# Moving work across the seam between an input product and an output product

## The chip, the cores and the metric

One core of a Trainium2 chip. The metric is device time in microseconds (us); of the kernel before, three runs gave a median of 2229.59 us.

## The reference, cut to what matters

Two transformer blocks over 256 rows of width 2048, all float32. The change acts in the first block, between its input product and its output product:

```python
mod = jax.nn.silu(c) @ w_ada[l] + b_ada[l]          # modulation, six parts of 2048
...
proj = h @ w_in[l]
...
o_sb = stick_breaking_attention(q_sb, k_sb, v_sb)    # 8 heads
...
o_ds = dsa_attention(q_ds, k_ds, v_ds, q_ix, k_ix, w_ix * idx_scale)  # 8 heads
merged = jnp.concatenate([rmsnorm(o_sb, sb_norm_g[l]), rmsnorm(o_ds, dsa_norm_g[l])], axis=-1)
x = x + g1 * (merged @ w_out[l])

# stick breaking, per 128 query rows
z = jnp.einsum('bqhd,bkhd->bhqk', qb, kb).astype(jnp.float32) * scale
log_1m = jnp.where(strict, jax.nn.log_sigmoid(-z), 0.0)
suffix = lax.cumsum(log_1m, axis=key_axis, reverse=True) - log_1m
w = jnp.where(strict, jnp.exp(jax.nn.log_sigmoid(z) + suffix), 0.0)
outs.append(jnp.einsum('bhqk,bkhd->bqhd', w.astype(vb.dtype), vb))
```

## The kernel before

Every float32 product is done in three TensorE terms: ScalarE copies a weight tile of 128x1024 to a rounded high part (`hi`, WHI), VectorE subtracts it for the low part (`lo`, WLO), and the activations are split the same way (HH, HLO). Weights come through a ring of four raw slots, and the split parts through a ring of four half slots; a half slot is one group of three terms on TensorE. The input product runs in chunks of eight half slots, with attention work hooked to numbered half slots (`at(t, ...)`); number 88 and later come behind its last product. The output product (`kout` with `w_out`) takes the rows of the sparse attention first (k tiles 8 to 15), because the stick-breaking attention is finished beside them: its steps are hooked to half slot i by `pe_go`, `act_go` and `dve_go`, each behind that half slot's own work on that engine. Between the two products stand `ds_norm` and `ds_scale` (the norm of the sparse outputs), `sb_z_*` (the stick-breaking scores, four pairs of heads), and `ds_turn` (four turns of the sparse outputs by TensorE, each evicted by VectorE). `ada_mac` sums the modulation on VectorE, and `ada_reduce` and `ada_out` close one part of it.

Of the kernel before, what the change touches and what calls it, by code (L numbers as in the profile page):

```python
# [61 lines left out]
GR = 1024  # L62
# [31 lines left out]
def build_program(nc, x, c, positions, w_ada, b_ada, norm1_g, w_in, sb_norm_g, dsa_norm_g, w_out, norm2_g,  # L94
# [6 lines left out]
    with ctx:  # L101
# [82 lines left out]
        class Tally:  # L184
# [9 lines left out]
            def at(self, name):  # L194
                return self.n.get(name, 0)
# [42 lines left out]
        place, g, cc = {}, 0, 0  # L238
# [1148 lines left out]
        def sb_z_pe(pe, hp):  # L1387

            if hp == 0:
                pe.wait_ge(S("t1_out"), len(TURN_AT))  # L1390
                pe.wait_ge(S("sm_lg"), 16)
                pe.wait_ge(S("sm_pt_out"), 8)
            elif hp == 1:
                pe.wait_ge(S("sm_o_out"), 8)
                pe.wait_ge(S("ada_out"), 8)
            elif hp == 2:
                pe.wait_ge(S("ev_act"), WEV1)
                pe.wait_ge(S("ev_dve"), WEV1)
            for a in range(2):
                h = 2 * hp + a  # L1400
                pe.matmul(PS[:, SB_Z[hp] + a, 0:T], b1(0, KSB + h * P), B1[:, 0:2, QSB + h * P:QSB + (h + 1) * P],
                          start=True, stop=True)
                mm = pe.matmul(PS[:, SB_Z[hp] + a, T:384], b1(1, KSB + h * P), b1(1, QSB + h * P), start=True, stop=True)
            mm.then_inc(S("sb_z"), 1)

        def sb_suffix_pe(pe, hp):

            pe.wait_ge(S("sb_sp"), hp + 1)
            if hp < 2:
                pe.wait_ge(S("ds_turned"), 2 * hp + 2)  # L1410
            else:
                pe.wait_ge(S("sb_arg"), hp - 1)
            for a in range(2):
                o = PS[:, SB_S[hp] + a, :]
                sp_ = SBE[hp][:, 384 * a:384 * (a + 1)]
                pe.matmul(o[:, 0:384], CST[:, C_U:C_U + P], sp_, start=True, stop=False)
                mm = pe.matmul(o[:, P:T], ones, sp_[:, T:384], start=False, stop=True)
            mm.then_inc(S("sb_suf"), 1)
# [80 lines left out]
        def stick_breaking_start(eng, who, tally):  # L1499


            if who == "act":
                for hp in range(2):
                    sb_exp_act(eng, hp)
            elif who == "pe":
                ds_norm(eng, who, tally)
                for hp in range(4):
                    sb_z_pe(eng, hp)
                for k in range(4):
                    ds_turn(eng, who, k)  # L1510
                eng.wait_ge(S("sb_zm"), 4)
            else:
                sb_z_dve(eng, 0)
                sb_z_dve(eng, 1)
                sb_z_dve(eng, 2)
                ds_turn(eng, who, 0)
                sb_z_dve(eng, 3)
                for k in range(1, 4):
                    ds_turn(eng, who, k)


        RL = TAIL1[:, 0:2048].rearrange("p (r n) -> p r n", r=2)
# [88 lines left out]
                    + [two(c0 + 2 * i * P) for i0 in (0, 2) for c0 in (QSB, KSB) for i in (i0, i0 + 1)])  # L1611

        TURN_AT = [30, 31, 32, 33, 34, 48, 49, 50, 51, 52, 54, 55, 66, 67, 73, 74, 80, 81]
        REDUCE_AT = {4: 37, 5: 61, 6: 75, 7: 88}
        GATE_PE = 70

        def reduce1(pe, u):
# [46 lines left out]
        def block1_beside(eng, who, tally, chain=None):  # L1664


            todo = {}

            def at(t, fn):
                todo.setdefault(t, []).append(fn)  # L1670

            pe, act, dve = who == "pe", who == "act", who == "dve"
            if act:
                at(27, lambda e: head_out(e, 2))
                for pc in first_pieces[3:]:
                    at(8 * pc.cn + 11, lambda e, pc=pc: first_out(e, pc, 2 * (pc.g0 + 4)))
            if pe or act:
                for k, t in enumerate(TURN_AT):
                    at(t if pe else t + 3, lambda e, k=k: turn1(e, who, k))
                at(GATE_PE if pe else GATE_PE + 3, lambda e: gate_row_out(e, who, 0))  # L1680
            for gi in range(len(IXG)):
                t = 35 + 2 * gi
                if pe:
                    at(t, lambda e, gi=gi: ix_pe(e, gi))
                elif act:
                    at(t + 3, lambda e, gi=gi: ix_act(e, gi))
                else:
                    for part in range(2):
                        at(t + 4 + part, lambda e, gi=gi, part=part: ix_dve(e, gi, part, chain))
            if dve:  # L1690
                at(29, lambda e: rope_first(e, "ix", chain))
                at(48, lambda e: rope_first(e, "ds", chain))
                for k in range(10):
                    at(51 + max(k - 1, 0), lambda e, k=k: topk_step(e, chain, k))
                for m, t in enumerate(MAC_AT):
                    if t > 23:
                        at(t, lambda e, m=m: ada_mac(e, *mac_of(m)))
            for u, t in REDUCE_AT.items():
                if pe:
                    at(t, lambda e, u=u: reduce1(e, u))  # L1700
                elif dve:
                    at(t + 3, lambda e, u=u: ada_out(e, u))

            steps = softmax_steps(eng, who, dsa_jobs(), tally, chain, banks=(4, 5, 6))
            offs = {"pe": (0, 4, 7), "dve": (3, 5, 10), "act": (4, 7, None)}[who]
            if act:
                at(88, lambda e: ds_norm(e, who, tally))
            elif dve:
                at(89, lambda e: (ds_norm(e, who, tally, chain), ds_scale(e)))
            for i in range(8):  # L1710
                for z, off in enumerate(offs):
                    if off is not None:
                        at(57 + 3 * i + off, lambda e, i=i, z=z: steps[z](i))
            return todo
# [7 lines left out]
        def stick_breaking_rest(eng, who, tally, chain=None):  # L1722
# [21 lines left out]
                    op.then_inc(S("m1_act" if who == "act" else "m1_dve"), 1)  # L1744

            def pe_go(i):
                if i in (3, 4):
                    for hp in (2 * i - 6, 2 * i - 5):
                        sb_suffix_pe(eng, hp)
                elif i == 5:  # L1750
                    for hp in range(4):
                        sb_o_pe(eng, hp)
                elif i == 7:
                    rms(eng, who, parts(), [1024] * 2, tally, chain)
                    eng.wait_ge(S("on_act"), 1)
                    eng.wait_ge(S("on_dve"), 1)
                    for k in range(4):
                        norm_turn(k)

            def act_go(i, weight):  # L1760
                if i in (1, 2):
                    sb_exp_act(eng, i + 1)
                elif i == 3:
                    for hp in range(4):
                        sb_ln_act(eng, hp)
                elif i == 5:
                    for hp in range(4):
                        sb_w_act(eng, hp)
                elif i == 7:
                    eng.wait_ge(S("sb_out"), 4)  # L1770
                    rms(eng, who, parts(), [1024] * 2, tally, chain)
                    weight(8)
                    weight(9)
                    eng.wait_ge(S("rm_r"), tally.at("rm"))
                    eng.activation(b1(0, QSB, 1024), b1(0, QSB, 1024), ACT.Copy, scale=ST[:, 24:25])\
                       .then_inc(S("on_act"), 1)
                    for k in range(4):
                        norm_turn(k)
                    eng.wait_ge(S("m1_act"), 2)
                    eng.wait_ge(S("m1_dve"), 2)  # L1780

            def dve_go(i, weight):
                if i == 3:
                    for hp in range(4):
                        sb_soft_dve(eng, hp)
                elif i in (4, 5):
                    for hp in (2 * i - 8, 2 * i - 7):
                        sb_arg_dve(eng, hp)
                elif i == 6:
                    for hp in range(4):  # L1790
                        sb_out_dve(eng, hp)
                elif i == 7:
# [403 lines left out]
        def _(act):  # L2196
            ty = Tally()
# [22 lines left out]
            for q in range(16, 24):  # L2220
                head_hi(act, q)
                if q in (18, 22):
                    head_out(act, (q - 18) // 4)
            block1_input(act, "act", block1_beside(act, "act", ty))
            stick_breaking_start(act, "act", ty)
            kout(act, "act", "w_out", w_out[0], 16, merged1_src, ty, order=W_OUT_ORDER, ahead=(8, 9),
                 early=stick_breaking_rest(act, "act", ty), wait=lambda e, kt: e.wait_ge(S("ds_turned"), (kt - 8) // 2 + 1) if kt > 7 else None,
                 beside=lambda e, kt: rms_x_squares(e, 0, 0, b1_junk) if kt == 8 else None)
            prep_norm(act, "act", ty, chain, x0=0)
# [17 lines left out]
        def _(dve):  # L2247
# [110 lines left out]
            def add_out(e, kt):  # L2358
                if kt == 1:
                    kout_add(e, "dve", "w_out", 16, 0, ty, True, GROW1, 32)  # L2360
                if kt == 6:
                    ada_out(e, 8, 1)

            kout(dve, "dve", "w_out", w_out[0], 16, merged1_src, ty, macs=MAC_OUT, beside=add_out, order=W_OUT_ORDER,
                 ahead=(8, 9), early=stick_breaking_rest(dve, "dve", ty, chain))
            kout_add(dve, "dve", "w_out", 16, 1, ty, True, GROW1, 32)
            ada_out(dve, 9, 2)
            dve.wait_ge(S("ada_out"), 10)
# [164 lines left out]
```

## Time and profile before

| | |
|---|---|
| median of three runs | 2229.59 us (2226.11 to 2230.08) |
| the profiled execution's own time | 2231.27 us |
| its span in the profile | 2229.5 us |
| TensorE matmul busy | 2130.6 us (96%) |
| VectorE busy | 1457.6 us (65%) |
| ScalarE busy | 1029.3 us (46%) |
| chain that ended last | PE 82%, DVE 8%, issue 3%, DMA 3%, ACT 2% |

PE is TensorE, DVE VectorE, ACT ScalarE; L12 is line 12 of the kernel. A row of the timeline has start, duration, engine, line, operation, what it writes and reads, the count of merged instructions and, in brackets, the engine's idle time before it with what ended it. The chain is followed back from the last instruction, each step to what released it. The last matmuls of the input product end near 377.8 us; the first of the output product starts at 388.86 us.

### The profile page before, as it was taken

To read this page: it belongs to the slowest core of one execution; us is meant where nothing else is said; L and a number is where in the kernel's file an instruction comes from. 1 tells how busy PE (TensorE), PEld (TensorE's weight loads), DVE (VectorE), ACT (ScalarE), POOL (GpSimd) and SP (SyncE) were. 2 spreads that over 40 slices of the span, in tenths; PEclk is the share of its full clock that TensorE was granted. 3 is DMA by queue.
4 is the path that set the end of the run, shared out by engine and by line. 5 is a ranking of instruction groups with operands and counts; after the bars stand their busy time and mean duration, and the time that the engine had idled before them with its cause. 6 is when DMAs were issued, how large, how long until landed. Compare 5 with 4: busy or idle time off the path is not lost.

```text
span 2229.5 us, 31100 instructions
## 1 busy us (share of the span) xinstructions
PE 2130.6 (96%) x12048; PEld 1865.8 (84%) x12048; DVE 1457.6 (65%) x2156; ACT 1029.3 (46%) x1536; POOL 135.2 (6%) x117
## 2 busy tenths in 40 slices
PE   4889999997999999998999999999999999999997
PEld 4778888787999999997888888888778988888876
DVE  5968997886677577656576666445466655455566
ACT  2234454534444445444455544444555544445454
POOL 0100000012000000000020201000001110000100
PEclk9999999998999999999999999999999999999999
DMA  9979797594777678547556555534434545444443
GB/s 355 390 276 340 237 371 279 186 334 139 233 231 231 206 238 267 179 132 264 187 182 191 160 173 171 160 128 151 157 144 175 184 148 192 147 145 140 170 162 121
DMA packets 244378, 461.17 MB, mean 207 GB/s; under 512 B 14751, under 2 KB 154253, under 8 KB 243725
## 3 DMA queue, kind: packets, MB, share of 16 engines
q1 hardware_dynamic: 244236, 459.22, 60.6%
q8 instruction: 98, 1.61, 0.3%
q14 instruction: 44, 0.35, 0.0%
HBM read 457.05 MB, written 2.12 MB: 206 GB/s over the span
## 4 chain that ended last, share of the span: by engine, by line
PE 82%; DVE 8%; issue 3%; DMA 3%; ACT 2%; SPq 1%; POOL 0%; DVEq 0%; ACTq 0%; POOLq 0%
PE PS L296 18%; PE PS L303 18%; PE PS L298 17%; PE PS L1238 7%; PE PS L1239 7%; PE PS L1243 7%; PE PS L1109 2%; DVE WLO L287 2%; DVE AD L383 1%; DMA AD<-w_ada 1%; DMA BIG<-w_ada 1%; ACT WHI L279 1%; PE PS L1052 1%; PE PS L1117 1%; PE PS L394 1%
## 5 line engine op out<-in xcount | busy, mean ns | idle before, releaser
L287 DVE TENSOR_TENSOR WLO<-RAWT,WHI 128x1024 fp32r<-128x1024 f32 (+5 forms) x694 | 832.2, 1204 | 416.6 <-ACT WHI L279 416.3
L279 ACT ACTIVATE WHI<-RAWT 128x1024 fp32r<-128x1024 f32 (+5 forms) x694 | 691.6, 1015 | 339.2 <-PE PS L1243 203.9
L296 PE MATMUL PS<-WHI,HH 128*128 128x512 f32 (+4 forms) x1944 | 778.1, 400 | 31.5 <-ACT WHI L279 15.4
L298 PE MATMUL PS<-WHI,HLO 128*128 128x512 f32 (+4 forms) x1944 | 756.7, 389 | 0.0
L303 PE MATMUL PS<-WLO,HH 128*128 128x512 f32 (+4 forms) x1944 | 518.7, 389 | 4.0 <-DVE WLO L287 4.0
L296 PEld LDWEIGHTS PS<-WHI,HH 128*128 128x128 f32 x1944 | 370.5, 191 | 109.4 <-issue 23.2
L303 PEld LDWEIGHTS PS<-WLO,HH 128*128 128x128 f32 x1944 | 369.3, 190 | 75.9 <-DVE WLO L287 6.7
L298 PEld LDWEIGHTS PS<-WHI,HLO 128*128 128x128 f32 x1944 | 371.4, 191 | 63.3
L1238 PE MATMUL PS<-HH,WHI 128*128 128x256 f32 x1376 | 331.6, 281 | 8.3 <-POOL HLO L975 4.7
L1239 PE MATMUL PS<-HLO,WHI 128*128 128x256 f32 x1376 | 330.2, 281 | 0.0
L1238 PEld LDWEIGHTS PS<-HH,WHI 128*128 128x128 f32 x1376 | 261.6, 190 | 10.1 <-POOL HLO L975 6.2
L1239 PEld LDWEIGHTS PS<-HLO,WHI 128*128 128x128 f32 x1376 | 261.9, 190 | 0.0
L1243 PE MATMUL PS<-HH,WLO 128*128 128x256 f32 x1376 | 188.7, 279 | 0.1
L1243 PEld LDWEIGHTS PS<-HH,WLO 128*128 128x128 f32 x1376 | 172.8, 189 | 0.3 <-DVE WLO L287 0.3
L1154 ACT ACTIVATE WK<-PS 128x384 f32<-128x384 f32 x48 | 23.6, 491 | 217.9 <-PE PS L1117 217.9
L383 DVE SCALAR_TENSOR_TENSOR AD<-AD,SM 128x1024 f32<-128x1024 f32 x83 | 110.3, 1329 | 13.7 <-DMA AD<-w_ada 13.1
L710 ACT ACTIVATE HH<-BIG 128x256 fp32r<-128x256 f32 x102 | 42.1, 415 | 113.6 <-PE PS L303 111.5
L716 DVE TENSOR_TENSOR HLO<-BIG,HH 128x256 fp32r<-128x256 f32 x102 | 48.4, 475 | 43.4 <-ACT HH L710 43.4
L805 POOL TENSOR_TENSOR X<-X,WK 128x512 f32<-128x512 f32 x16 | 24.3, 1549 | 567.1 <-DVE WK L802 567.1
L383 DVE SCALAR_TENSOR_TENSOR BIG<-AD,SM,BIG 128x1024 f32<-128x1024 f32 x45 | 57.7, 1282 | 0.8
L710 ACT ACTIVATE HH<-AD 128x256 fp32r<-128x256 f32 x64 | 26.5, 414 | 57.5 <-PE PS L303 57.3
L1293 POOL COPY SM<-PV 128x16 f32 (+2 forms) x22 | 22.5, 1024 | 444.6 <-DVE WK L1275 444.6
(283 smaller groups left out, 1624.3 us busy)
## 6 DMA issues: line engine op xcount, KB each, us to landing
RAWT<-w_up SPq DMA_DIRECT2D x168, 512.0 KB, 4.8
AD<-w_ada SPq DMA_DIRECT2D x152, 512.0 KB, 6.1
RAWT<-w_in SPq DMA_DIRECT2D x72, 1024.0 KB, 5.2
RAWT<-w_out SPq DMA_DIRECT2D x96, 512.0 KB, 4.2
RAWT<-w_down SPq DMA_DIRECT2D x86, 512.0 KB, 4.8
RAWT<-w_in SPq DMA_DIRECT2D x40, 924.0 KB, 4.9
BIG<-w_ada SPq DMA_DIRECT2D x40, 512.0 KB, 10.3
RAWT<-w_in SPq DMA_DIRECT2D x16, 832.0 KB, 4.5
```

The source lines that it names most:

```text
L279: act.activation(WHI[:, (q % HL) * GR:(q % HL) * GR + size], r, ACT.Copy).then_inc(S("hi_done"), 1)
L287: dve.tensor_tensor(WLO[:, (q % HL) * GR:(q % HL) * GR + size], r, h.bitcast(F32), ALU.subtract)\
L296: pe.matmul(o, lh, wh, start=first and bank not in seen, stop=False)
L298: pe.matmul(o, ll, wh, start=False, stop=False)
L303: mm = pe.matmul(o, lh, wl, start=False, stop=last and bank not in left)
L383: dve.scalar_tensor_tensor(acc, w, CS[:, kt:kt + 1], acc, ALU.mult, ALU.add)\
L710: eng.activation(HHv[:, r, :], src(kt), ACT.Copy).then_inc(S("st_hi"), 1)
L716: eng.tensor_tensor(HLv[:, r, :], src(kt), HHv[:, r, :].bitcast(F32), ALU.subtract)\
L1109: mm = eng.matmul(blk(bank(0, b), hf), l, r, start=z == 0, stop=z == len(prs) - 1)
L1238: pe.matmul(o, WHI[:, wt[k, t]], HHv[:, kt, :], start=kt == 0 and t % 2 == 0, stop=False)
L1239: pe.matmul(o, WHI[:, wt[k, t]], HLv[:, kt, :], start=False, stop=False)
L1243: mm = pe.matmul(ffn_tile(par, t), WLO[:, wt[k, t]], HHv[:, kt, :], start=False, stop=kt == KT - 1 and t % 2 == 1)
```

## The change

The first two half slots of the output product's weights (0 and 1 in its order) are split by ScalarE and VectorE at hooks 88 to 90 of the input product, around `ds_norm`, and no more inside the output product. The last modulation reduction of this stretch (`ada_reduce` of part 7) moves from hook 88 to behind half slot 1 of the output product, its `ada_out` to half slot 3. TensorE's first turn goes ahead of the fourth score pair, and VectorE's evictions of turns 1 to 3 go behind the first activation split of the output product. The exponentials of pairs 2 and 3 move from half slots 1 and 2 to 0 and 1, all four argument steps and weights to half slot 4, the output products to half slot 4 and their evictions to half slot 5.

```diff
--- before.py
+++ after.py
@@ -1392,7 +1392,6 @@
                 pe.wait_ge(S("sm_pt_out"), 8)
             elif hp == 1:
                 pe.wait_ge(S("sm_o_out"), 8)
-                pe.wait_ge(S("ada_out"), 8)
             elif hp == 2:
                 pe.wait_ge(S("ev_act"), WEV1)
                 pe.wait_ge(S("ev_dve"), WEV1)
@@ -1408,6 +1407,8 @@
             pe.wait_ge(S("sb_sp"), hp + 1)
             if hp < 2:
                 pe.wait_ge(S("ds_turned"), 2 * hp + 2)
+                if hp:
+                    pe.wait_ge(S("ada_out"), 8)
             else:
                 pe.wait_ge(S("sb_arg"), hp - 1)
             for a in range(2):
@@ -1504,19 +1505,18 @@
                     sb_exp_act(eng, hp)
             elif who == "pe":
                 ds_norm(eng, who, tally)
-                for hp in range(4):
+                for hp in range(3):
                     sb_z_pe(eng, hp)
-                for k in range(4):
+                ds_turn(eng, who, 0)
+                sb_z_pe(eng, 3)
+                for k in range(1, 4):
                     ds_turn(eng, who, k)
                 eng.wait_ge(S("sb_zm"), 4)
             else:
-                sb_z_dve(eng, 0)
-                sb_z_dve(eng, 1)
-                sb_z_dve(eng, 2)
+                for hp in range(3):
+                    sb_z_dve(eng, hp)
                 ds_turn(eng, who, 0)
                 sb_z_dve(eng, 3)
-                for k in range(1, 4):
-                    ds_turn(eng, who, k)
 
 
         RL = TAIL1[:, 0:2048].rearrange("p (r n) -> p r n", r=2)
@@ -1611,7 +1611,7 @@
                     + [two(c0 + 2 * i * P) for i0 in (0, 2) for c0 in (QSB, KSB) for i in (i0, i0 + 1)])
 
         TURN_AT = [30, 31, 32, 33, 34, 48, 49, 50, 51, 52, 54, 55, 66, 67, 73, 74, 80, 81]
-        REDUCE_AT = {4: 37, 5: 61, 6: 75, 7: 88}
+        REDUCE_AT = {4: 37, 5: 61, 6: 75}
         GATE_PE = 70
 
         def reduce1(pe, u):
@@ -1703,10 +1703,15 @@
 
             steps = softmax_steps(eng, who, dsa_jobs(), tally, chain, banks=(4, 5, 6))
             offs = {"pe": (0, 4, 7), "dve": (3, 5, 10), "act": (4, 7, None)}[who]
+            out0 = 2 * place["w_out"][0]
             if act:
+                at(88, lambda e: hi(e, out0 // 2, 0, 4, 0, GR))
                 at(88, lambda e: ds_norm(e, who, tally))
+                at(89, lambda e: hi(e, out0 // 2, 0, 4, 1, GR))
             elif dve:
+                at(89, lambda e: lo(e, out0 // 2, 0, 0, GR))
                 at(89, lambda e: (ds_norm(e, who, tally, chain), ds_scale(e)))
+                at(90, lambda e: lo(e, out0 // 2, 0, 1, GR))
             for i in range(8):
                 for z, off in enumerate(offs):
                     if off is not None:
@@ -1744,12 +1749,15 @@
                     op.then_inc(S("m1_act" if who == "act" else "m1_dve"), 1)
 
             def pe_go(i):
-                if i in (3, 4):
+                if i == 1:
+                    eng.wait_ge(S("ds_turned"), 4)
+                    ada_reduce(eng, 7)
+                elif i in (3, 4):
                     for hp in (2 * i - 6, 2 * i - 5):
                         sb_suffix_pe(eng, hp)
-                elif i == 5:
-                    for hp in range(4):
-                        sb_o_pe(eng, hp)
+                    if i == 4:
+                        for hp in range(4):
+                            sb_o_pe(eng, hp)
                 elif i == 7:
                     rms(eng, who, parts(), [1024] * 2, tally, chain)
                     eng.wait_ge(S("on_act"), 1)
@@ -1758,12 +1766,12 @@
                         norm_turn(k)
 
             def act_go(i, weight):
-                if i in (1, 2):
-                    sb_exp_act(eng, i + 1)
+                if i in (0, 1):
+                    sb_exp_act(eng, i + 2)
                 elif i == 3:
                     for hp in range(4):
                         sb_ln_act(eng, hp)
-                elif i == 5:
+                elif i == 4:
                     for hp in range(4):
                         sb_w_act(eng, hp)
                 elif i == 7:
@@ -1780,13 +1788,17 @@
                     eng.wait_ge(S("m1_dve"), 2)
 
             def dve_go(i, weight):
-                if i == 3:
+                if i == 0:
+                    for k in range(1, 4):
+                        ds_turn(eng, who, k)
+                elif i == 3:
+                    ada_out(eng, 7)
                     for hp in range(4):
                         sb_soft_dve(eng, hp)
-                elif i in (4, 5):
-                    for hp in (2 * i - 8, 2 * i - 7):
+                elif i == 4:
+                    for hp in range(4):
                         sb_arg_dve(eng, hp)
-                elif i == 6:
+                elif i == 5:
                     for hp in range(4):
                         sb_out_dve(eng, hp)
                 elif i == 7:
@@ -2223,7 +2235,7 @@
                     head_out(act, (q - 18) // 4)
             block1_input(act, "act", block1_beside(act, "act", ty))
             stick_breaking_start(act, "act", ty)
-            kout(act, "act", "w_out", w_out[0], 16, merged1_src, ty, order=W_OUT_ORDER, ahead=(8, 9),
+            kout(act, "act", "w_out", w_out[0], 16, merged1_src, ty, order=W_OUT_ORDER, ahead=(0, 1, 8, 9),
                  early=stick_breaking_rest(act, "act", ty), wait=lambda e, kt: e.wait_ge(S("ds_turned"), (kt - 8) // 2 + 1) if kt > 7 else None,
                  beside=lambda e, kt: rms_x_squares(e, 0, 0, b1_junk) if kt == 8 else None)
             prep_norm(act, "act", ty, chain, x0=0)
@@ -2362,7 +2374,7 @@
                     ada_out(e, 8, 1)
 
             kout(dve, "dve", "w_out", w_out[0], 16, merged1_src, ty, macs=MAC_OUT, beside=add_out, order=W_OUT_ORDER,
-                 ahead=(8, 9), early=stick_breaking_rest(dve, "dve", ty, chain))
+                 ahead=(0, 1, 8, 9), early=stick_breaking_rest(dve, "dve", ty, chain))
             kout_add(dve, "dve", "w_out", 16, 1, ty, True, GROW1, 32)
             ada_out(dve, 9, 2)
             dve.wait_ge(S("ada_out"), 10)
```

## Rows read from the trace of the kernel before

**Rows 1.** Timeline from 366 to 428 us, all engines, around the seam.
```profile
376.40 1.42 DVE L1496 TENSOR_SCALAR BIG<-BIG,SM 128x1024 f32<-128x1024 f32 x2
...
379.96 0.96 DVE L1437 SCALAR_TENSOR_TENSOR WK<-PS,CST 128x768 f32<-128x768 f32 x1 [1.25 <-PE PS L1403]
...
384.33 0.88 DVE L1484 TENSOR_SCALAR BIG<-PS,PV 128x256 f32<-128x256 f32 x2 [0.79 <-PE PS L1478]
385.12 0.95 DVE L1437 SCALAR_TENSOR_TENSOR WK<-PS,CST 128x768 f32<-128x768 f32 x1
...
385.99 2.43 DVE L1484 TENSOR_SCALAR BIG<-PS,PV 128x256 f32<-128x256 f32 x6
...
388.86 0.77 PE L296 MATMUL PS<-WHI,HH 128*128 128x512 f32 x1 [3.25 <-DVE HLO L716]
```

**Rows 2.** Chain that ended last, from 366 to 428 us: start, us, what.
```profile
376.83 1.68 PE PS L394 x16
```

**Rows 3.** Windows: us, busy of PE, PEld, DVE, ACT, POOL, granted clock, DMA share, GB/s.
```profile
388.00:398.00 10.00, 9.14 (x28) 7.28 (x29) 10.00 (x14) 9.91 (x14) 0.00 (x0) 0.66 0.68 222
398.00:408.00 10.00, 10.00 (x46) 7.78 (x45) 7.34 (x10) 5.15 (x7) 0.00 (x0) 1.00 0.57 218
```

## The prediction

> TensorE bounds the kernel almost everywhere, and here it stands open: between the two products it runs out of work and waits 3.25 us for VectorE's first activation split [rows 1]. That wait is on the chain that ended last.
>
> On VectorE the split stands behind the evictions of turns 1 to 3, 2.43 us, which now come after it [rows 1]. Ahead of them the score steps went at TensorE's pace: from the first, at 379.96 us, to the end of the fourth, near 386.0 us, 6.1 us pass. Once the 1.68 us reduction is out of the way [rows 2], TensorE is ahead, and four score steps of 0.96 us and one turn's eviction of 0.88 us run back to back, 4.7 us [rows 1]. One low split of a weight, about 1.2 us, now stands behind the scaling that ends at 377.82 us, so that the first score step starts near 379.0 us. The activation split then ends near 384.2 us and the output product starts there instead of at 388.86 us: 4.6 us less.
>
> The reduction comes back inside the product, where TensorE is full: 1.7 us more [rows 2]. The wait also was followed by a granted clock of 0.66 over 10 us, and then 1.00 [rows 3], which is some 3.4 us lost at the lower level; with hardly a pause I expect most of it back, say 2.7 us. The two weight splits lie in gaps of ScalarE and VectorE. The stick-breaking steps moved among half slots change which products cover them and hardly the sum; VectorE's evictions of the outputs then delay the second norm about as much as its earlier start gives. Sum: -4.6 + 1.7 - 2.7 = -5.6 us.
>
> The strongest way to the other side: the first weights land after 372 us, ScalarE stands in front of them and the norm starts late, the clock still falls, and later steps wait on VectorE at half slots 2 to 5; the start's gain is spent and the kernel takes 2231 us.
>
> I predict 2224.0 us, between 2220.0 and 2229.0 us. Chances: 0.6 faster by over 0.2%, 0.34 within 0.2%, 0.06 slower by over 0.2%.

## The result and the profile after

| | before | after |
|---|---|---|
| median over 20 runs each | 2224.87 us (2217.06 to 2231.36) | 2217.45 us (2214.47 to 2228.73) |
| ratio | | 0.9972, 95% interval 0.9959 to 0.9985 |
| profiled execution's own time, its span | 2231.27 us, 2229.5 us | 2225.18 us, 2223.4 us |
| TensorE matmul busy | 2130.6 us (96%) | 2124.9 us (96%) |
| VectorE busy | 1457.6 us (65%) | 1457.5 us (66%) |

The change made the kernel faster by 0.28%, which is 6.2 us of 2224.87 (3.3 to 9.1 us by the interval); the two medians lie 7.4 us apart, inside that interval. VectorE does the same work, and TensorE is busy 5.7 us less. Here is the timeline of the kernel after, around the seam, to be read beside [rows 1]. The same code has other line numbers in it: L1437 has become L1438, and L1484 L1485.

```profile
373.40 1.06 ACT L279 ACTIVATE WHI<-RAWT 128x1024 fp32r<-128x1024 f32 x1 [5.43 <-DMA RAWT<-w_out]
...
378.75 1.42 DVE L1497 TENSOR_SCALAR BIG<-BIG,SM 128x1024 f32<-128x1024 f32 x2
...
380.07 1.22 DVE L287 TENSOR_TENSOR WLO<-RAWT,WHI 128x1024 fp32r<-128x1024 f32 x1
...
381.21 2.68 DVE L1438 SCALAR_TENSOR_TENSOR WK<-PS,CST 128x768 f32<-128x768 f32 x3
...
383.81 0.87 DVE L1485 TENSOR_SCALAR BIG<-PS,PV 128x256 f32<-128x256 f32 x2
...
384.59 0.95 DVE L1438 SCALAR_TENSOR_TENSOR WK<-PS,CST 128x768 f32<-128x768 f32 x1
...
385.87 0.43 DVE L716 TENSOR_TENSOR HLO<-BIG,HH 128x256 fp32r<-128x256 f32 x1 [0.33 <-ACT HH L710]
386.21 2.44 DVE L1485 TENSOR_SCALAR BIG<-PS,PV 128x256 f32<-128x256 f32 x6
```

VectorE does three score steps (L1438) back to back, then one turn's eviction (L1485) and the fourth score step, then the activation split (L716); the six evictions of turns 1 to 3 stand behind it. ScalarE's first weight copy stood waiting for the weights until 373.40 us. The chain of the kernel after has the reduction inside the product, where [rows 2] had it ahead of the scores:

```profile
392.16 1.68 PE PS L394 x16
```

Its window over the start of the product, with the granted clock in the column behind POOL, is at 1.00 where [rows 3] had 0.66:

```profile
388.00:398.00 10.00, 10.00 (x54) 8.49 (x53) 9.86 (x14) 9.92 (x14) 0.00 (x0) 1.00 0.91 311
```

The profiled executions reach the seam at different times: the one after is 1.8 us later there. So I count from an anchor in each trace, the start of the input product's last four low-weight matmuls (L303). TensorE's timeline before, with anchor (375.75), low-weight matmuls of output half slots 0 and 1, start of half slot 8 (431.52) and, much later, the first matmul of the stage behind the product (L956):

```profile
375.75 1.08 PE L303 MATMUL PS<-WLO,HH 128*128 128x512 f32 x4
...
392.40 1.91 PE L303 MATMUL PS<-WLO,HH 128*128 128x512 f32 x4
396.37 1.07 PE L303 MATMUL PS<-WLO,HH 128*128 128x512 f32 x4
...
427.13 1.97 PE L1733 MATMUL PS<-CST,BIG 128*128 128x128 f32 x16 [0.85 <-ACT BIG L1775]
...
431.52 0.50 PE L296 MATMUL PS<-WHI,HH 128*128 128x512 f32 x1 [2.43 <-DVE HLO L716]
...
509.28 2.79 PE L956 MATMUL PS<-CST,BIG 128*128 128x128 f32 x12 [6.49 <-ACT BIG L885]
```

The same of the kernel after:

```profile
377.56 1.08 PE L303 MATMUL PS<-WLO,HH 128*128 128x512 f32 x4
...
386.40 0.47 PE L296 MATMUL PS<-WHI,HH 128*128 128x512 f32 x1 [0.77 <-issue]
...
388.32 1.08 PE L303 MATMUL PS<-WLO,HH 128*128 128x512 f32 x4
391.08 1.07 PE L303 MATMUL PS<-WLO,HH 128*128 128x512 f32 x4
...
422.63 1.91 PE L1738 MATMUL PS<-CST,BIG 128*128 128x128 f32 x16
...
426.57 0.50 PE L296 MATMUL PS<-WHI,HH 128*128 128x512 f32 x1 [2.04 <-DVE HLO L716]
...
504.95 2.79 PE L956 MATMUL PS<-CST,BIG 128*128 128x128 f32 x12 [6.49 <-ACT BIG L885]
```

Time since the anchor, in us, worked out from these rows and their like in the traces of the experiments below:

| kernel | first output matmul | half slot 1, low weights | half slot 8 | next stage |
|---|---|---|---|---|
| before | 13.11 | 20.62 | 55.77 | 133.53 |
| after | 8.84 | 13.52 | 49.01 | 127.39 |
| after, turn order put back | 11.31 | 17.57 | 53.06 | 129.24 |
| after, early weights put back | 8.33 | 14.15 | 49.63 | 127.40 |
| after, reduction put back | 9.97 | 14.65 | 48.32 | 126.72 |
| after, stick-breaking steps put back | 8.65 | 13.34 | 50.33 | 126.52 |
| before, pause filled | 13.06 | 17.75 | 52.92 | 130.67 |
| before, turn order changed alone | 10.12 | 15.92 | 51.37 | 129.10 |

From before to after: the first output matmul comes 4.27 us sooner; the stretch from there to the low weights of half slot 1 shrinks from 7.51 to 4.68 us, 2.83 us; from there to half slot 8 it grows by 0.34 us, of which the reduction is 1.68 us; at half slot 8 the change is 6.76 us ahead, at the next stage 6.14 us. The expectations below count from the last input matmul, 1.1 us behind the anchor, and to the end of half slot 1, 1.1 us behind the start of its low-weight matmuls; so their 12.0 us is 13.1 us here, and their 8.6 and 5.8 us are 7.5 and 4.7 us.

### The profile page after: what moved, and what is told of

The parts are those of the page before. It is cut to its first block, busy times and chain, and to the rows that moved or that the text cites. A ratio compares the mean times of both kernels' runs of the same rounds, so it can differ in the third digit from the quotient of the medians.

```text
span 2223.4 us, 31099 instructions
## 1 busy us (share of the span) xinstructions
PE 2124.9 (96%) x12048; PEld 1863.1 (84%) x12048; DVE 1457.5 (66%) x2156; ACT 1029.3 (46%) x1536; POOL 135.1 (6%) x117
## 4 chain that ended last, share of the span: by engine, by line
PE 82%; DVE 8%; issue 3%; DMA 3%; ACT 2%; SPq 1%; POOL 0%; DVEq 0%; ACTq 0%; POOLq 0%
PE PS L296 18%; PE PS L303 18%; PE PS L298 17%; PE PS L1238 7%; PE PS L1239 7%; PE PS L1243 7%; PE PS L1109 2%; DVE WLO L287 2%; DMA BIG<-w_ada 2%; DVE AD L383 1%; ACT WHI L279 1%; PE PS L1052 1%; DMA AD<-w_ada 1%; PE PS L394 1%; PE PS L1117 1%
## 5 line engine op out<-in xcount | busy, mean ns | idle before, releaser
L303 PE MATMUL PS<-WLO,HH 128*128 128x512 f32 (+4 forms) x1944 | 515.8, 387 | 4.1 <-DVE WLO L287 4.1
L303 PEld LDWEIGHTS PS<-WLO,HH 128*128 128x128 f32 x1944 | 367.4, 189 | 74.4 <-DVE WLO L287 6.7
L716 DVE TENSOR_TENSOR HLO<-BIG,HH 128x256 fp32r<-128x256 f32 x102 | 48.4, 474 | 40.8 <-ACT HH L710 40.8
```

Source lines behind the costliest of these rows:

```text
L303: mm = pe.matmul(o, lh, wl, start=False, stop=last and bank not in left)
L716: eng.tensor_tensor(HLv[:, r, :], src(kt), HHv[:, r, :].bitcast(F32), ALU.subtract)\
```

## Experiments

Each was timed with 10 runs of its own beside runs of the kernel before, and each ratio is to those runs. An interval of a ratio is 0.0016 to 0.0020 to either side, some 4 us, so the whole times alone seldom tell two kernels apart; the parts are sized by one trace of each kernel. The first four put one part of the change back.

**Turn order put back**

```diff
-                for hp in range(3):
+                for hp in range(4):
                     sb_z_pe(eng, hp)
-                ds_turn(eng, who, 0)
-                sb_z_pe(eng, 3)
-                for k in range(1, 4):
+                for k in range(4):
                     ds_turn(eng, who, k)
...
                 ds_turn(eng, who, 0)
                 sb_z_dve(eng, 3)
+                for k in range(1, 4):
+                    ds_turn(eng, who, k)
...
-                if i == 0:
-                    for k in range(1, 4):
-                        ds_turn(eng, who, k)
-                elif i == 3:
+                if i == 3:
```

> The changed kernel with the turn order alone put back: all four score pairs ahead of the turns on TensorE, and VectorE's evictions of turns 1 to 3 ahead of the first activation split. Theory (the output product started late because those evictions, 2.4 us, stood before the split, and the pause then halved TensorE's clock): from the last input product matmul to the first output product matmul 10.2 us instead of 7.8 us, the first two half slots take 8.6 us instead of 5.8 us, and the kernel takes 5.2 us more than the changed one, 1.5 us less than before (ratio 0.999). Rival (early weights or the moved reduction carry the gain): at most 2 us more than the changed kernel, ratio 0.998.

Measured: ratio to before 0.9993 (0.9974 to 1.0013), median 2221.32 us. TensorE's timeline of this kernel:

```profile
375.44 1.08 PE L303 MATMUL PS<-WLO,HH 128*128 128x512 f32 x4
386.75 0.50 PE L296 MATMUL PS<-WHI,HH 128*128 128x512 f32 x1 [3.25 <-issue]
...
390.04 1.31 PE L303 MATMUL PS<-WLO,HH 128*128 128x512 f32 x4
393.01 1.07 PE L303 MATMUL PS<-WLO,HH 128*128 128x512 f32 x4
...
428.50 0.50 PE L296 MATMUL PS<-WHI,HH 128*128 128x512 f32 x1 [2.04 <-DVE HLO L716]
```

The 3.25 us pause is back, and the first matmul is 2.47 us later than in the changed kernel, as expected. Its granted clock over the same stretch:

```profile
387.00:389.00 2.00, 2.00 (x6) 1.58 (x6) 1.97 (x3) 2.00 (x5) 0.00 (x0) 0.52 1.02 416
389.00:391.00 2.00, 2.00 (x7) 1.54 (x7) 2.00 (x3) 1.98 (x2) 0.00 (x0) 0.63 0.76 195
391.00:393.00 2.00, 2.00 (x10) 1.64 (x9) 2.00 (x3) 1.99 (x4) 0.00 (x0) 1.00 1.00 348
```

The clock fell to half again but came back sooner than before, so that 1.58 us were lost here (6.26 us instead of 4.68 us) and not 2.8 us. At half slot 8 this kernel is 4.05 us behind the changed one, more than the rival's 2 us. At the next stage it is only 1.85 us behind: in this execution the clock did not fall at half slot 8, as it did in the changed one. By the ratios of the runs the part put back costs 0.0021, 4.7 us, but the two intervals overlap (0.9974 to 1.0013 and 0.9959 to 0.9985).

**Early weights put back**

```diff
-                at(88, lambda e: hi(e, out0 // 2, 0, 4, 0, GR))
...
-                at(89, lambda e: hi(e, out0 // 2, 0, 4, 1, GR))
...
-                at(89, lambda e: lo(e, out0 // 2, 0, 0, GR))
...
-                at(90, lambda e: lo(e, out0 // 2, 0, 1, GR))
...
-ahead=(0, 1, 8, 9)
+ahead=(8, 9)
```

> The changed kernel with the first two weight splits put back inside the output product. Theory: they were hidden mostly; TensorE starts some 0.5 us sooner and then waits about 1 us for the second half slot, in all 1 us more than the changed kernel, 5.7 us less than before (ratio 0.9974). Rival (the early weights are the main cause): 3 us or more above the changed kernel, with a wait for a weight's split ahead of the first half slot (ratio 0.9985 or more).

Measured: ratio 0.9975 (0.9959 to 0.9991), median 2217.10 us. Its timeline shows the two small waits:

```profile
384.43 0.47 PE L296 MATMUL PS<-WHI,HH 128*128 128x512 f32 x1 [0.27 <-ACT WHI L279]
...
388.29 0.51 PE L296 MATMUL PS<-WHI,HH 128*128 128x512 f32 x1 [0.85 <-DVE HLO L716]
```

TensorE starts 0.51 us sooner and is 0.62 us behind the changed kernel at half slot 8, and level with it (0.01 us) at the next stage. The early weights are worth 0.6 us at most and are not the main cause.

**Reduction put back**

```diff
-        REDUCE_AT = {4: 37, 5: 61, 6: 75}
+        REDUCE_AT = {4: 37, 5: 61, 6: 75, 7: 88}
...
                 pe.wait_ge(S("sm_o_out"), 8)
+                pe.wait_ge(S("ada_out"), 8)
...
-                if hp:
-                    pe.wait_ge(S("ada_out"), 8)
...
-                if i == 1:
-                    eng.wait_ge(S("ds_turned"), 4)
-                    ada_reduce(eng, 7)
-                elif i in (3, 4):
+                if i in (3, 4):
...
-                    ada_out(eng, 7)
```

> The changed kernel with the modulation reduction of part 7 put back ahead of the score pairs, and its sum with it. Theory: the 1.7 us of the reduction are only moved; the first output product matmul comes 1.5 us later (9.3 us after the last input product matmul), the 1.7 us behind half slot 1 are gone, the clock stays up, and the total is within 0.5 us of the changed kernel, 6.5 us below before (ratio 0.997). Rival (its move opened the path): 1.7 us or more above the changed kernel, more if the clock falls again.

Measured: ratio 0.9971 (0.9954 to 0.9989), median 2217.87 us. The first output matmul comes 1.13 us later, half slots 0 and 1 run at the same pace (4.68 us), and at half slot 8 this kernel is 0.69 us ahead of the changed one. Moving the reduction gained nothing and cost 0.7 us in the trace.

**Stick-breaking steps put back**

```diff
-                    if i == 4:
-                        for hp in range(4):
-                            sb_o_pe(eng, hp)
+                elif i == 5:
+                    for hp in range(4):
+                        sb_o_pe(eng, hp)
...
-                if i in (0, 1):
-                    sb_exp_act(eng, i + 2)
+                if i in (1, 2):
+                    sb_exp_act(eng, i + 1)
...
-                elif i == 4:
+                elif i == 5:
                     for hp in range(4):
                         sb_w_act(eng, hp)
...
-                elif i == 4:
-                    for hp in range(4):
+                elif i in (4, 5):
+                    for hp in (2 * i - 8, 2 * i - 7):
                         sb_arg_dve(eng, hp)
-                elif i == 5:
+                elif i == 6:
```

> The changed kernel with the stick-breaking steps put back to half slots 1, 2, 4, 5 and 6 as before. Theory: the start is as in the changed kernel (7.8 us, full clock), and only TensorE's wait of 0.85 us ahead of the second norm's turns comes back and the wait behind them grows by 0.4 us: 1.2 us more than the changed kernel, 5.5 us less than before (ratio 0.9975). Rival (these moves carry the gain): 3 us or more above the changed kernel.

Measured: ratio 0.9985 (0.9968 to 1.0001), median 2220.08 us. TensorE's timeline has the waits of before:

```profile
421.81 1.97 PE L1738 MATMUL PS<-CST,BIG 128*128 128x128 f32 x16 [0.85 <-ACT BIG L1783]
426.21 0.50 PE L296 MATMUL PS<-WHI,HH 128*128 128x512 f32 x1 [2.43 <-DVE HLO L716]
```

At half slot 8 it is 1.32 us behind the changed kernel: the 0.85 us wait ahead of the second norm's turns and 0.39 us of the one behind them are back. The clock did not fall at half slot 8 in this execution, so it is ahead again at the next stage. The ratio puts the part at 0.0013, 2.9 us, with an interval that holds both the trace's 1.3 us and the rival's 3 us. The size of this part in the total is not settled.

**Before, with the pause filled**

```diff
                 eng.wait_ge(S("sb_zm"), 4)
+                for _ in range(4):
+                    eng.matmul(PS[:, 0, 0:384], ones, CST[:, C_SBM:C_SBM + 384], start=True, stop=True)
```

> The kernel before with four matmuls of constants, 128x384 in float32, about 0.65 us each, put into TensorE's pause behind the fourth score step's mask; their result is overwritten. Nothing else moves. Theory (the pause of 3.25 us is what brings the lower clock): the first output product matmul still comes about 12.0 us after the last input product matmul, but the first two half slots take 5.8 us instead of 8.6 us, and the kernel takes 2.7 us less than before (ratio 0.9988). Rival (the lower clock has another cause, as VectorE's load or the DMA): they still take 8.6 us and the time is that of before.

Measured: TensorE's timeline, the added matmuls (L1513) where the pause was:

```profile
375.31 1.08 PE L303 MATMUL PS<-WLO,HH 128*128 128x512 f32 x4
...
385.69 2.85 PE L1513 MATMUL PS<-CST 128*128 128x384 f32 x8 [0.52 <-DVE WK L1437]
388.37 0.50 PE L296 MATMUL PS<-WHI,HH 128*128 128x512 f32 x1
...
390.32 1.07 PE L303 MATMUL PS<-WLO,HH 128*128 128x512 f32 x4
393.06 1.07 PE L303 MATMUL PS<-WLO,HH 128*128 128x512 f32 x4
```

Windows of the kernel before, at half clock from 389 to 395 us:

```profile
389.00:391.00 2.00, 2.00 (x5) 1.61 (x6) 2.00 (x3) 2.00 (x4) 0.00 (x0) 0.50 0.58 227
...
393.00:395.00 2.00, 2.00 (x7) 1.52 (x6) 2.00 (x2) 1.97 (x3) 0.00 (x0) 0.50 0.80 256
```

The same windows of this kernel:

```profile
389.00:391.00 2.00, 2.00 (x10) 1.62 (x9) 2.00 (x4) 2.00 (x4) 0.00 (x0) 1.00 0.24 98
...
393.00:395.00 2.00, 2.00 (x10) 1.63 (x10) 2.00 (x3) 1.97 (x3) 0.00 (x0) 1.00 0.81 234
```

The output product starts at the same distance (13.06 us), and half slots 0 and 1 then take 4.69 us instead of 7.51 us. The lead is 2.85 us at half slot 8 and 2.86 us at the next stage. VectorE's work and the start of the product are unchanged, so it is the pause that brings the lower clock here, and that clock costs 2.8 us. This is one trace, but the granted clock of the runs agrees: its mean over the whole kernel was 0.9870 in the ten runs of this kernel and 0.9856 in the 13 of the kernel before beside it, and 6 us at half clock out of 2225 us is 0.0013. The whole time does not resolve it: ratio 0.9999 (0.9982 to 1.0016), which holds the expected 0.9988 as well as no gain.

**Before, with the turn order changed alone**

```diff
-                for hp in range(4):
+                for hp in range(3):
                     sb_z_pe(eng, hp)
-                for k in range(4):
+                ds_turn(eng, who, 0)
+                sb_z_pe(eng, 3)
+                for k in range(1, 4):
                     ds_turn(eng, who, k)
...
                 sb_z_dve(eng, 3)
-                for k in range(1, 4):
-                    ds_turn(eng, who, k)
...
-                if i == 3:
+                if i == 0:
+                    for k in range(1, 4):
+                        ds_turn(eng, who, k)
+                elif i == 3:
```

> The kernel before with the turn order alone changed: the first turn ahead of the fourth score pair, and VectorE's evictions of turns 1 to 3 behind the first activation split of the output product. Early weights, the reduction's move and the stick-breaking moves are left out. Theory (this part closes most of the pause and keeps the clock up): the first output product matmul comes 1.9 us sooner than before, half slots 0 and 1 run at the full clock, with up to 0.7 us of wait between them for VectorE, and the start of half slot 8 comes 3.5 to 4.0 us sooner; the kernel takes 3.7 us less than before (ratio 0.9983). Rival (the evictions only make room in company with the early weights and the moved reduction): the second half slot waits 2 us or more for VectorE's splits, and at most 1.5 us are gained (ratio 0.9993 or more).

Measured: ratio 0.9989 (0.9972 to 1.0007), median 2221.03 us. TensorE's timeline:

```profile
377.06 1.08 PE L303 MATMUL PS<-WLO,HH 128*128 128x512 f32 x4
...
387.18 0.47 PE L296 MATMUL PS<-WHI,HH 128*128 128x512 f32 x1 [0.27 <-ACT WHI L279]
...
389.10 1.08 PE L303 MATMUL PS<-WLO,HH 128*128 128x512 f32 x4
391.03 0.50 PE L296 MATMUL PS<-WHI,HH 128*128 128x512 f32 x1 [0.85 <-DVE HLO L716]
...
392.98 1.08 PE L303 MATMUL PS<-WLO,HH 128*128 128x512 f32 x4
...
428.43 0.80 PE L296 MATMUL PS<-WHI,HH 128*128 128x512 f32 x1 [2.43 <-DVE HLO L716]
```

The first output matmul comes 2.99 us sooner than before, 1.1 us better than expected, and the clock stays up. At half slot 8 this kernel is 4.40 us ahead, at the next stage 4.43 us. The wait for the second half slot, 2 us by the rival, is 0.85 us. The interval of the whole time is too wide to confirm the trace's size by itself: it holds the expected 0.9983 and the rival's 0.9993.

## Why the prediction was right in its main mechanism and wrong in its time

Distances in this part are counted in one trace of each kernel, from the start of the input product's last four low-weight matmuls (the anchor) to a point behind it. "The next stage" is the first matmul behind the output product.

**The main cause.** Between the two products TensorE had no work and waited 3.25 us for VectorE's first activation split, which stood behind the evictions of turns 1 to 3, 2.43 us. Putting them behind the split closed the pause and with it the fall of TensorE's clock. The changed kernel with this order alone put back had its 3.25 us pause again and was 4.05 us later at half slot 8 of the output product. The kernel before with this order alone changed was 4.40 us ahead at half slot 8, of the 6.76 us that the full change is ahead there. The whole times point the same way without resolving the size: with the order alone put back the ratio to before was 0.9993 (0.9974 to 1.0013), with the order alone changed 0.9989 (0.9972 to 1.0007), and the full change has 0.9972 (0.9959 to 0.9985).

**The time itself: forecast 2224.0 us, between 2220.0 and 2229.0 us; measured 2217.45 us.** The step that failed is the base that the saving was taken from: 2229.59 us, a median of three runs, when 20 runs of the same kernel have their median at 2224.87 us and reach from 2217.06 to 2231.36 us. That is 4.7 us of the 6.5 us by which the forecast missed. The range allowed for the mechanism to be off by 4 us and had nothing for the base. The other 1.8 us are the saving: 5.6 us was forecast, the medians differ by 7.4 us, the ratio gives 6.2 us and the trace 6.14 us at the next stage. That the forecast saving is so near the last two is in part luck, as one of its steps missed by 1.3 us and something that it did not foresee took 0.6 us back.

**The start of the output product: forecast 4.6 us sooner, measured 4.27 us.** The forecast had the score steps back to back on VectorE, one eviction between them and three turns' evictions behind the split, and so they ran. What it left out is the landing of the first weights. ScalarE waited for them until 373.40 us, and the norm behind them began 0.56 us later from the anchor than before. That was the beginning of the slower case that the prediction named, in which late weights hold up the norm, at a fraction of its price.

**The clock: forecast 2.7 us given back, measured 2.83 us.** Before, TensorE had turned blocks of 128 columns and then stood idle for 3.25 us; the granted clock was then 0.50 from 389 to 395 us, the 1.2 GHz level, and matmuls of 512 columns started 0.43 us apart instead of 0.23 us. With the pause filled by matmuls of constants and nothing else changed, the clock stayed at 1.00, the 2.4 GHz level, and from the first output matmul to the low-weight matmuls of half slot 1 it took 4.69 us instead of 7.51 us. At this place the clock fell in both traced kernels that had the pause of 3.25 us and in none of the six others, whose longest was 0.85 us. The Trainium skill, "TensorE: Matmul & The Clock Gate", section "Wait — 56ns, not 53.3ns?", gives 426.7 and 215.7 ns from start to start for matmuls of 512 columns back to back at the two levels; the trace agrees on the first and shows 0.23 us for the second, where each matmul has a weight load of its own.

**The reduction: forecast 1.7 us more inside the product, measured 1.68 us.** With the reduction alone put back ahead of the scores, the first output matmul came 1.13 us later, but half slot 8 came 0.69 us sooner. So its move bought less at the start than it cost behind it.

**The early weight splits: forecast to lie in gaps of ScalarE and VectorE, which held only in part.** With them alone put back into the output product, it started 0.51 us sooner, TensorE then waited 0.85 us for the second half slot, and half slot 8 came 0.62 us later. At the next stage the two kernels were level.

**The stick-breaking steps: forecast to change hardly anything, measured 1.3 us gained.** This is the step of the mechanism that failed. The prediction held that VectorE's evictions of the outputs would delay the second norm by as much as its earlier start gave. In the trace VectorE evicted the four outputs in 2.48 us and ScalarE's part of the norm followed at once, the wait of 0.85 us ahead of the norm's turns vanished, and the one behind them went from 2.43 to 2.04 us. With those steps alone put back both waits returned, and half slot 8 came 1.32 us later.

**What the parts add up to.** Put back one at a time, the turn order, the stick-breaking steps, the early weights and the reduction were worth 4.05, 1.32, 0.62 and -0.69 us at half slot 8, 5.3 us in sum, where the whole change is worth 6.76 us. In the trace with the turn order put back the clock came back 1.25 us sooner than in that of the kernel before, which is most of the difference.

**What was not foreseen later on: 0.62 us lost.** From half slot 8 to the next stage the changed kernel took 78.38 us, the one before 77.76 us. The waits of TensorE in this stretch are the same (6.49 us at its end), but eleven half slots took 2.80 us each, where they took 2.75 us before. So they did in the kernel with the reduction alone put back (78.40 us in all); the kernel with the early weights alone put back kept 2.75 us (77.77 us). But two others with the early weights kept 2.75 us too, so the cause stays open.

## What to carry to other kernels

Where a product waits at a seam for one engine's first split, list what that engine does ahead of it and put behind the split everything that only later steps need. Here a reorder of three turns' evictions of 0.8 us each was worth 4.4 us in the trace, because the pause of 3.25 us was paid for again afterwards: behind it TensorE ran for some 6 us at half its clock. Weights split early and a reduction moved out of the way were worth at most 0.6 us and -0.7 us here. An absolute forecast needs a base whose own spread is known: take the saving from the trace, and widen the range by the spread of the runs.

## What the runs showed that was not expected

The granted clock fell not only behind the long pause: at half slot 8, behind sixteen turns of 128 columns and a pause of 2.04 to 2.44 us, it fell to 0.50 in six of the eight traced kernels and stayed at 1.00 in two (the ones with the turn order and with the stick-breaking steps put back). From half slot 8 to the next stage those two took 76.18 and 76.19 us. Of the other six, the four whose half slots kept the pace of 2.75 us took 77.73 to 77.77 us, so one such fall is worth 1.6 us, and one trace of each kernel can mislead by that much; the two with half slots of 2.80 us took 78.38 and 78.40 us. The Trainium skill, "TensorE: Matmul & The Clock Gate", section "What's actually happening", says of a kernel's start that the number of slow matmuls differs between runs of the same kernel. The falls here lie in the middle of a kernel, and each kernel has one trace, so no run here shows whether one kernel has them in some executions and not in others.

Executions also differ away from the seam: the anchor lay between 375.31 and 377.56 us in the eight traces, although hardly anything ahead of it was changed, and the kernel before ranged over 14.3 us in 20 runs. Differences of 3 us between whole times of 10 runs were at the edge of what the intervals resolve. Distances inside the traces differ less: where the same work ran at the same clock and pace, they agreed to 0.05 us (13.11 and 13.06 us to the first output matmul, 77.73 to 77.77 us behind half slot 8).
